# A sample token's page scores: transposed pages and products on TensorE, or products and halving additions on Pool

## The chip, the cores and the metric

The kernel runs on the eight NeuronCores of one Trainium2 chip. All cores run the same program on their own share of the work; nothing is exchanged between them. The metric is the time of the slowest core in microseconds (us). TensorE is called PE, VectorE DVE, ScalarE ACT, GpSimd Pool; SP is the engine that issues most of the DMAs.

## What is computed

One layer of a hybrid decoder: a shared input projection, a gated recurrence beside a differential attention, an output projection, a gated feed-forward part and a gated input embedding, each with its RMS norm. A prompt of 2048 tokens and 8 sample tokens with 512 past positions each (4 pages of 128 rows, found through a page table) go through the same weights. What matters here is the attention of a sample token: for each of 4 heads and 2 components (64 numbers each) its query is multiplied with all 512 cached keys and its own new key, and a softmax follows.

```python
def probs(q, k):
    s = jnp.einsum('bqhd,bkhd->bhqk', q.astype(jnp.float32), k.astype(jnp.float32)) * scale
    return jax.nn.softmax(jnp.where(mask, s, NEG_INF), axis=-1)

w = probs(q1, k1) - lam * probs(q2, k2)
return jnp.einsum('bqhk,bkhe->bqhe', w, v.astype(jnp.float32))
```

## The kernel before

Each core owns 256 prompt queries and one sample token. Three stages follow one another: `project` (five groups of 410 columns through the input projection, the recurrence, keys and values written to a scratch in HBM), `attend` (the attention of the own queries and the sample token) and `feed` (output projection, feed-forward, embedding gate). Each stage gives every engine a program of its own, written out by hand; the engines meet through semaphores, and each engine runs its program strictly in order.

`attend` has eight units, one for each of 4 heads and 2 tiles of 128 queries. In step s PE computes the scores of unit s+1 in two halves (`scores`, L1215), turns the value blocks of the next head (`turn_values`) and the weights of unit s-1 (`turn_weights`, both L1225), and multiplies turned weights with values (`values`, L1246). DVE masks the scores out of PSUM and takes maxima (`masked`, L1097), makes the largest negative (`maximum`, L1105), the ratio of the two softmax sums (`ratios`, L1110) and the difference of the two softmaxes (`combine`, L1117, called softmax_difference in the rows), and splits one chunk of weights (`split_lo`, L287). ACT takes the exponentials (`exponentials`, L991), copies turned blocks out of PSUM (`turned`, L998, `values_taken`, L1004) and rounds the next head's keys (`keys_hi`, L987). Pool subtracts the rounded keys from the keys (`keys_lo`, L966, written to keys_split); PE needs the result for the first unit of a head (`k_lo`).

The sample token's work is strewn between these as `sample(i)`, one numbered piece on each engine. Its key pages come by four indirect DMAs from Pool (L972), its value pages by four more (L974); Pool issues all eight before any `keys_lo` of heads 1 to 3. On PE, `sample(0)` to `sample(3)` transpose the four pages of one head each into the one PSUM bank `sample_ps` (L1255), in steps 1, 2 and 3; ACT copies the bank into pages_k_T after each (L1017), and the next `sample` waits for that copy. `sample(4)` (L1260) computes the score of the new key, DVE copies it into sample_stats (L1122), and `sample(5)` (L1265) computes the 8 x 512 page scores with 512-column products, in step 4. The softmax of the sample (`sample(6)`), the turn of its weights and the products with the value pages follow in steps 5 to 7 and behind the loop.

The order on Pool is the part that a sentence can't show well:

```python
            pool.wait_ge(job_done, N_KEPT * GROUPS)
            pool.wait_ge(k_in, 16)
            for j in range(PAGES):
                pool.indirect_dma_start(pages_k[:, j], None, io["cache_k"], bass.IndirectOffsetOnAxis(ap=idx[:, 1, j:j + 1], axis=0)).then_inc(pk_in, 16)
            for j in range(PAGES):
                pool.indirect_dma_start(pages_v[:, j], None, io["cache_v"], bass.IndirectOffsetOnAxis(ap=idx[:, 1, j:j + 1], axis=0)).then_inc(pv_in, 16)
            for h in range(1, HEADS):
                for half in range(2):
                    keys_lo(h, half)
```

Of the kernel before, what the change touches and what calls it, by code (L numbers as in the profile page):

```python
# [23 lines left out]
P = 128  # L24
# [15 lines left out]
HEADS = 4  # L40
# [137 lines left out]
def build(nc, io):  # L178
    with ExitStack() as stack:
# [22 lines left out]
        q8 = lasting("sample_queries", [P, HEADS, COMP])  # L202
        idx = lasting("page_rows", [P, 2, PAGES], I32)
# [19 lines left out]
        kept_in = [sem(f"weights_in_place_{n}") for n in range(IN_PLACE)]  # L223
        max_done = sem("scores_masked")
        w_hi, w_lo, w_lo_pool = sem("weights_hi"), sem("weights_split"), sem("weights_split_by_pool")
        s_pe, mix_ready = sem("sample_pe"), sem("mixed_ready")
# [33 lines left out]
        def load_kept(sp, n):  # L260
            if n >= C_OUT:
                sp.wait_ge(own_done, n - C_OUT + 1)
            elif n >= N_KEPT:
                sp.wait_ge(job_done, xl_of_last + n - N_KEPT + 1)
            sp.dma_start(in_place(n)[:], io["weights"][n]).then_inc(kept_in[n], 16)
# [8 lines left out]
        def split_hi(act, n):  # L274
            if n < IN_PLACE:
                act.wait_ge(kept_in[n], 16)
# [25 lines left out]
        for b in range(2):  # L302
            if b == 1:
# [39 lines left out]
                w_lo, job_done, own_done, evacuated, own_taken, gl_used, k_of_last)]  # L343
        mix, banks, attention = attend(nc, io, sem, S, ones, ident, eps, nlam, sub08, k_new, v_new, hs, rope, k_f, kk, v_f, vv, mask, v_out, k_raw, v_stage, conv_both, h_both, load_kept, weights, prob, qq, q8, idx, loaded, stored, keys_split, room2,
                     Space(nc, h_at[0], kept_at), kept_at, load_chunk, split_hi, split_lo, blocks, lo_ready, job_done, evacuated, gl_used, s_pe, mix_ready, max_done)
# [31 lines left out]
def project(nc, io, sem, S, small, ones, ident, sp8, half_sp, neg_half_sp, half_b, eps, nlam, sub08, k_new, v_new, h_last, h_both,  # L377
            conv_both, hs, rope, room, hT, squares, x, k_f, kk, v_f, mask, k_raw, v_stage, q_raw, q_swap, q_cos, gl, qq, q8, idx, loaded, stored, keys_split, v_out, load_kept, split_hi, split_lo, split_lo_pool, lo_ready, blocks,
            w_lo, job_done, own_done, evacuated, own_taken, gl_used, k_of_last):
# [18 lines left out]
    with ExitStack() as ctx:  # L398
# [242 lines left out]
        def project_vector(dve):  # L641
# [166 lines left out]
            V.tensor_copy(q[HD:, 1:HEADS * COMP:COMP + 2], q_raw[HD:, :, OWN])  # L808
            dve.wait_ge(q_hi, 1)
# [61 lines left out]
def attend(nc, io, sem, S, ones, ident, eps, nlam, sub08, k_new, v_new, hs, rope, k_f, kk, v_f, vv, mask, v_out, k_raw, v_stage, conv_both, h_both, load_kept, weights, prob, qq, q8, idx, loaded, stored, keys_split, room, own_room, mix_at,  # L871
           load_chunk, split_hi, split_lo, blocks, lo_ready, job_done, evacuated, gl_used, s_pe, mix_ready, max_done):
# [18 lines left out]
    wT = room("weights_T", [P, 4, 512])  # L891

    pages_k = own_room("pages_k", [P, PAGES, HEADS * P])
    pages_v = own_room("pages_v", [P, PAGES, HEADS * P])
    ksT = own_room("pages_k_T", [P, HEADS, PAGES * PAGE])

    with ExitStack() as ctx:
# [12 lines left out]
        s_act, s_dve = sem("sample_act"), sem("sample_dve")  # L910
# [51 lines left out]
        def attend_gpsimd(pool):  # L962
            def keys_lo(h, half):
                pool.wait_ge(k_hi, 2 * h + half + 1)
                k = slice(HALF_KEYS * half, HALF_KEYS * half + HALF_KEYS)
                nc.gpsimd.tensor_tensor(kk[:, 1, k], k_f[:, k], kk[:, 0, k].bitcast(F32), ALU.subtract).then_inc(k_lo, 1)  # L966


            pool.wait_ge(job_done, N_KEPT * GROUPS)
            pool.wait_ge(k_in, 16)  # L970
            for j in range(PAGES):
                pool.indirect_dma_start(pages_k[:, j], None, io["cache_k"], bass.IndirectOffsetOnAxis(ap=idx[:, 1, j:j + 1], axis=0)).then_inc(pk_in, 16)  # L972
            for j in range(PAGES):
                pool.indirect_dma_start(pages_v[:, j], None, io["cache_v"], bass.IndirectOffsetOnAxis(ap=idx[:, 1, j:j + 1], axis=0)).then_inc(pv_in, 16)  # L974
            for h in range(1, HEADS):
                for half in range(2):
                    keys_lo(h, half)

        def attend_scalar(act):
# [58 lines left out]
            for s in range(UNITS):  # L1038
# [13 lines left out]
                if 2 <= s <= 3:  # L1052
                    sample(2 * s - 4)
# [10 lines left out]
                if 2 <= s <= 3:  # L1064
                    sample(2 * s - 3)
# [12 lines left out]
            act.wait_ge(s_pe, 9)  # L1078
# [5 lines left out]
        def attend_vector(dve):  # L1084
# [34 lines left out]
            def sample(i):  # L1119
                if i == 4:  # L1120
                    dve.wait_ge(s_pe, 5)
                    V.tensor_copy(st[:, 0:1], x_ps[0:COMP, 0:1]).then_inc(s_dve, 1)  # L1122
                if i == 5:
                    dve.wait_ge(s_pe, 6)
# [3 lines left out]
                if i == 6:  # L1128

                    dve.wait_ge(s_act, 5)  # L1130
# [6 lines left out]
                if i == 7:  # L1137
                    dve.wait_ge(s_pe, 7)
                    V.reduce_sum(w4[:], x_ps[:, 0:PAGES * COMP].rearrange("p (j h c) -> p j h c", j=PAGES, c=2), axis=AX).then_inc(s_dve, 1)
                if i == 8:  # L1140
                    dve.wait_ge(s_pe, 8)
# [31 lines left out]
            for s in range(UNITS):  # L1173
# [11 lines left out]
                if s == 4:  # L1185
                    sample(4)
# [16 lines left out]
        def attend_tensor(pe):  # L1203
# [101 lines left out]
            for s in range(UNITS):  # L1305
# [9 lines left out]
                if 2 <= s <= 3:  # L1315
                    sample(2 * s - 3)
# [8 lines left out]
                if 1 <= s <= 2:  # L1325
                    sample(2 * s - 2)
                if s == 3:
# [29 lines left out]
def feed(nc, io, sem, S, ones, eps, rope, banks, own_room, room, mix, load_chunk, split_hi, split_lo, blocks, lo_ready, feed_done, down_used, s_pe, mix_ready):  # L1357
# [19 lines left out]
    with ExitStack() as ctx:  # L1377
# [37 lines left out]
        def feed_sync(sp):  # L1415
            sp.wait_ge(s_pe, 8)
# [375 lines left out]
```

## Time and profile before

| | |
|---|---|
| median of 3 runs | 770.67 us (769.21 to 770.89) |
| profiled execution | 770.26 us |
| its span, first to last instruction of the slowest core | 768.4 us |
| spans of the eight cores | 758.1 to 768.4 us |
| busy: PE, DVE, ACT, Pool | 697.4, 485.0, 422.8, 76.9 us |

The profile is of core 2, the slowest. Times in rows count from the start of its span. An engine's idle time in front of an instruction stands in brackets, with what ended it. PEclk is the share of TensorE's full clock of 2.4 GHz that was granted; in detail it is either full or half. The feed-forward stage fills the right half of the span, the projection the left; attention lies between 353 and 478 us.

### The profile page before, as it was taken

To read this page: it belongs to the slowest core of one execution; us is meant where nothing else is said; L and a number is where in the kernel's file an instruction comes from. 1 tells how busy PE (TensorE), PEld (TensorE's weight loads), DVE (VectorE), ACT (ScalarE), POOL (GpSimd) and SP (SyncE) were. 2 spreads that over 40 slices of the span, in tenths; PEclk is the share of its full clock that TensorE was granted. 3 is DMA by queue.
4 is the path that set the end of the run, shared out by engine and by line. 5 is a ranking of instruction groups with operands and counts; after the bars stand their busy time and mean duration, and the time that the engine had idled before them with its cause. 6 is when DMAs were issued, how large, how long until landed. Compare 5 with 4: busy or idle time off the path is not lost.

```text
span 768.4 us, 11296 instructions; the slowest of 8 cores (758.1 to 768.4 us)
## 1 busy us (share of the span) xinstructions
PE 697.4 (91%) x4540; PEld 645.4 (84%) x4540; DVE 485.0 (63%) x695; ACT 422.8 (55%) x638; POOL 76.9 (10%) x43
## 2 busy tenths in 40 slices
PE   3999999999999999897688999988999999999890
PEld 1878989989998999895467689968999999999790
DVE  3879974864954955853875673477566566444743
ACT  5598268359359347532657685535544544544651
POOL 0035103003003000010511200002000000000200
PEclk9999999999999999998689998999999999999996
DMA  8800290290180193275933022333555555555225
GB/s 260 289 4 1 45 165 0 67 205 21 44 165 1 45 164 105 46 189 149 243 100 110 1 83 57 91 115 100 179 189 186 181 183 189 177 185 190 83 83 55
DMA packets 32932, 91.15 MB, mean 119 GB/s; under 512 B 4656, under 2 KB 14128, under 8 KB 31984
## 3 DMA queue, kind: packets, MB, share of 16 engines
q1 hardware_dynamic: 32240, 88.33, 42.7%
q0 software_dynamic: 640, 2.10, 1.0%
q8 instruction: 36, 0.59, 0.3%
q14 instruction: 16, 0.13, 0.1%
HBM read 78.71 MB, written 10.53 MB: 116 GB/s over the span
## 4 chain that ended last, share of the span: by engine, by line
PE 69%; DVE 15%; ACT 8%; DMA 4%; issue 2%; POOL 1%; SPq 1%; POOLq 0%; ACTq 0%; DVEq 0%
PE acc L168 26%; PE scores_ps L168 19%; PE turned L168 10%; PE out_ps L1246 4%; PE scores_ps L1215 4%; DMA x<-x 3%; PE turned L1225 2%; DVE scores L1097 2%; PE gates L830 2%; DVE x L650 1%; DVE normed L656 1%; DVE weights L287 1%; DVE states L694 1%; ACT recurrence_gate L573 1%; ACT states L572 1%
## 5 line engine op out<-in xcount | busy, mean ns | idle before, releaser
L168 PEld LDWEIGHTS acc<-normed,weights_kept 128*128 128x128 f32 x1056 | 192.8, 192 | 17.5 <-issue 5.6
L168 PE MATMUL acc<-normed,weights_kept 128*128 128x410 f32 (+1 forms) x1056 | 201.8, 350 | 5.1 <-DVE weights_kept L287 2.7
L287 DVE TENSOR_TENSOR weights<-weights_raw,weights 128x1024 fp32r<-128x1024 f32 x80 | 97.9, 1225 | 92.4 <-ACT weights L281 92.3
L281 ACT ACTIVATE weights<-weights_raw 128x1024 fp32r<-128x1024 f32 x80 | 84.5, 1058 | 61.6 <-PE scores_ps L168 42.5
L168 PEld LDWEIGHTS acc<-normed,weights 128*128 128x128 f32 x576 | 103.0, 192 | 11.1 <-issue 7.1
L168 PE MATMUL acc<-normed,weights 128*128 128x410 f32 (+1 forms) x576 | 106.4, 345 | 6.2 <-DVE normed L656 5.9
L168 PE MATMUL scores_ps<-normed_own,weights 128*128 128x258 f32 x768 | 93.2, 282 | 0.0
L168 PEld LDWEIGHTS scores_ps<-normed_own,weights 128*128 128x128 f32 x768 | 92.5, 189 | 0.0
L168 PE MATMUL turned<-normed_own,weights 128*128 128x258 f32 x480 | 62.0, 287 | 4.1 <-POOL normed_own L1432 2.7
L168 PEld LDWEIGHTS turned<-normed_own,weights 128*128 128x128 f32 x480 | 59.6, 192 | 6.2 <-issue 3.2
L1097 DVE CUSTOM_DVE_ANT_0 scores<-scores_ps,mask 128x1024 f32<-128x1024 f32 x32 | 37.9, 1222 | 38.1 <-PE scores_ps L1215 37.8
L168 PE MATMUL scores_ps<-feed_forward,weights 128*128 128x258 f32 x396 | 47.8, 282 | 0.0
L168 PEld LDWEIGHTS scores_ps<-feed_forward,weights 128*128 128x128 f32 x396 | 47.6, 189 | 0.0
L1215 PE MATMUL scores_ps<-keys_split,queries 64*128 64x512 f32 x192 | 31.3, 465 | 12.4 <-DVE chunk_maxima L1097 6.7
L510 POOL TENSOR_TENSOR squares<-squares 128x1640 f32<-128x1640 f32 (+1 forms) x8 | 23.5, 2942 | 187.9 <-ACT squares L536 187.6
L663 DVE SCALAR_TENSOR_TENSOR convolved<-xl_behind_its_past,small_constants,convolved 128x410 f32<-128x410 f32 x60 | 38.8, 646 | 2.1
L555 ACT ACTIVATE xl_behind_its_past<-acc 128x410 f32<-128x410 f32 x20 | 10.2, 512 | 51.8 <-PE acc L168 51.6
L1246 PEld LDWEIGHTS out_ps<-values,weights_T 128*128 128x128 f32 x256 | 35.0, 218 | 3.6 <-issue 3.1
L1246 PE MATMUL out_ps<-values,weights_T 128*128 128x128 f32 x256 | 37.4, 306 | 0.2 <-ACT weights_T L998 0.2
L1215 PEld LDWEIGHTS scores_ps<-keys_split,queries 64*128 64x128 f32 x192 | 19.9, 214 | 20.0 <-issue 6.3
L991 ACT ACTIVATE scores<-scores,minus_maximum 128x2048 f32<-128x2048 f32 x16 | 32.0, 2003 | 7.9 <-DVE minus_maximum L1105 7.9
L650 DVE SCALAR_TENSOR_TENSOR x<-x,small_constants,rstd 128x410 f32<-128x410 f32 x40 | 25.0, 693 | 16.8 <-ACT rstd L542 16.6
(241 smaller groups left out, 909.4 us busy)
## 6 DMA issues: line engine op xcount, KB each, us to landing
weights_raw<-weights SPq DMA_DIRECT2D x80, 512.0 KB, 3.7
weights_kept_raw<-weights SPq DMA_DIRECT2D x24, 512.0 KB, 12.1
x<-x SPq DMA_DIRECT2D x20, 410.0 KB, 13.7
scratch_vT<-v_columns SPq DMA_DIRECT2D x20, 205.0 KB, 5.5
scratch_kT<-k_columns SPq DMA_DIRECT2D x5, 820.0 KB, 12.9
keys<-scratch_kT SPq DMA_DIRECT2D x3, 1024.0 KB, 8.1
values_T<-scratch_vT SPq DMA_DIRECT2D x3, 1024.0 KB, 11.8
rope_tables<-rope SPq DMA_DIRECT2D x5, 410.0 KB, 13.9
```

Source lines behind the costliest of these rows:

```text
L168: ins = nc.tensor.matmul(out, lhs(k, a), rhs(k, b), start=first and k == 0 and i == 0, stop=last and k == n - 1 and i == 2)
L281: nc.scalar.activation(kept_slot(n)[:, 0], raw[n % RAWS][:], ACT.Copy).then_inc(w_hi, 1)
L287: nc.vector.tensor_tensor(w[:, 1], whole, w[:, 0].bitcast(F32), ALU.subtract).then_inc(w_lo, 1)
L510: nc.gpsimd.tensor_tensor(a[:, 0:half], a[:, 0:half], a[:, half:2 * half], ALU.add).then_inc(halved, 1)
L650: ins = V.scalar_tensor_tensor(x[g % 2][:, k], x[g % 2][:, k], gain[:, k:k + 1], rstd[:], ALU.mult, ALU.mult)
L663: link(V.scalar_tensor_tensor(y, xpad[:, c, j:j + G], conv_w[:, c, j:j + 1], y, ALU.mult, ALU.add))
L830: ins = T.matmul(gate_ps[h][:, 0:G], gate_w[rows, c], xc[rows, (LC * g + c) % XC], start=True, stop=True)
L991: A.activation(prob[u % 2][:, c], prob[u % 2][:, c], ACT.Exp, bias=nm[:, u % 2, c:c + 1], scale=QSCALE, accum_out=ls[:, u % 2, c:c + 1]).t ...
L1097: V.tensor_tensor_reduce(out=prob[u % 2][:, c, k], in0=s_ps[c][:], in1=mask[:, km], scale=1.0, scalar=-BIG, op0=ALU.add, op1=ALU.max, accu ...
L1215: ins = T.matmul(s_ps[c][:, 512 * n:512 * n + 512], qq[rows, a, h, t * P:t * P + P], kk[rows, b, half * 1024 + 512 * n:half * 1024 + 512 * ...
L1225: ins = T.transpose(wt_ps[n % 2][:, j * P:j * P + P], src[:, (4 * key[2] + j) * P:(4 * key[2] + j + 1) * P], ident[:])
L1246: ins = T.matmul(o_ps, wT[:, part, j * P:j * P + P], vv[:, t], start=t == 0, stop=t == KEYS - 1)
```

## The change

Core of the diff, with what is only bookkeeping left out:

```diff
+        q_new = lasting("sample_q", [P, HEADS])
-        kept_in = [sem(f"weights_in_place_{n}") for n in range(IN_PLACE)]
+        kept_in = [sem(f"weights_in_place_{n}") for n in range(N_KEPT)]
...
+            V.tensor_copy(q_new[:], q_raw[:, :, OWN]).then_inc(q_new_ready, 1)
...
-    ksT = own_room("pages_k_T", [P, HEADS, PAGES * PAGE])
+    prod = own_room("page_products", [P, PAGES, HEADS * P])
...
+            def page_scores():
+                pool.wait_ge(pk_in, 16 * PAGES)
+                pool.wait_ge(s_act, 1)
+                row = q_row[:].rearrange("p (o n) -> p o n", o=1).broadcast_to([P, PAGES, HEADS * P])
+                nc.gpsimd.tensor_tensor(prod[:], pages_k[:], row, ALU.mult).then_inc(s_steps, 1)
+                t = prod[:].rearrange("p j (c d) -> p (j c) d", d=HD)
+                n = HD // 2
+                step = 1
+                while n > 1:
+                    pool.wait_ge(s_steps, step)
+                    nc.gpsimd.tensor_tensor(t[:, :, 0:n], t[:, :, 0:n], t[:, :, n:2 * n], ALU.add).then_inc(s_steps, 1)
+                    n //= 2
+                    step += 1
+                pool.wait_ge(s_steps, step)
+                nc.gpsimd.tensor_tensor(s_tok[:], t[:, :, 0], t[:, :, 1], ALU.add).then_inc(s_pool, 1)
+            keys_lo(1, 0)
+            keys_lo(1, 1)
             pool.wait_ge(job_done, N_KEPT * GROUPS)
-            pool.wait_ge(k_in, 16)
...
-            for h in range(1, HEADS):
-                for half in range(2):
-                    keys_lo(h, half)
+            keys_lo(2, 0)
+            keys_lo(2, 1)
+            page_scores()
+            keys_lo(3, 0)
+            keys_lo(3, 1)
...
             def sample(i):          # ACT
-                if i < HEADS:
-                    act.wait_ge(s_pe, i + 1)
-                    A.activation(ksT[:, i], x_ps[:], ACT.Copy).then_inc(s_act, 1)
+                if i == 0:
+                    act.wait_ge(s_pe, 1)
+                    A.activation(q_row[:], x_ps[:], ACT.Copy).then_inc(s_act, 1)
...
             def sample(i):          # PE
-                if i < HEADS:
-                    pe.wait_ge(pk_in, 16 * PAGES)
-                    wait_if_any(pe, s_act, i)
-                    for j in range(PAGES):
-                        ins = T.transpose(x_ps[:, j * PAGE:j * PAGE + PAGE], pages_k[:, j, i * P:i * P + P], ident[:])
+                if i == 0:
+                    pe.wait_ge(q_new_ready, 1)
+                    for h in range(HEADS):
+                        ins = T.transpose(x_ps[:, h * P:h * P + P], q_new[:, h:h + 1].broadcast_to([P, P]), ident[:])
                     ins.then_inc(s_pe, 1)
                 if i == 4:
-                    pe.wait_ge(s_act, HEADS)
+                    pe.wait_ge(s_act, 1)
...
                 if i == 5:
                     pe.wait_ge(s_dve, 1)
-                    for h in range(HEADS):
-                        ins = T.matmul(x_ps[0:COMP], q8[:, h], ksT[:, h], start=h == 0, stop=h == HEADS - 1)
+                    pe.wait_ge(s_pool, 1)
+                    for j in range(PAGES):
+                        ins = T.transpose(x_ps[0:COMP, j * PAGE:j * PAGE + PAGE], s_tok[:, j * COMP:j * COMP + COMP], ident[:])
                     ins.then_inc(s_pe, 1)
```

The query of the sample token is turned into a row that stands in all 128 partitions (PE, `sample(0)` at the end of step 0; ACT copies it into `q_row` there). Pool multiplies the untransposed pages (a cached row in each partition) with that row, 2048 products per partition, and adds halves until each of the 32 groups of 64 (4 pages, 4 heads, 2 components) is one number. PE turns the 128 x 8 scores of each page into 8 x 128, in place of the 8 x 512 products. `sample(4)` moves from step 3 to step 2 on PE and from step 4 to step 3 on DVE. Pool splits the keys of head 1 before the page loads, and the scores stand between the keys of heads 2 and 3. The counts that other engines wait for are renumbered. The semaphores of the 24 weight loads in place become 12, each used twice.

## Rows read from the trace of the kernel before

**Rows 1.** The page, part 4: shares of the chain that ended last, by engine.

```profile
PE 69%; DVE 15%; ACT 8%; DMA 4%; issue 2%; POOL 1%; SPq 1%; POOLq 0%; ACTq 0%; DVEq 0%
```

**Rows 2.** Stretches: length, busy of PE, PEld, DVE, ACT, POOL; PEclk, DMA share, GB/s.

```profile
372.00:388.00 16.00, 11.53 (x57) 9.14 (x58) 13.89 (x15) 7.23 (x9) 5.33 (x3) 0.57 0.98 260
...
444.00:454.00 10.00, 9.27 (x76) 7.63 (x74) 8.86 (x21) 8.63 (x17) 0.00 (x0) 1.00 0.04 6
...
530.00:720.00 190.00, 189.30 (x1577) 188.84 (x1576) 109.21 (x141) 91.07 (x134) 0.00 (x0) 1.00 0.56 184
...
388.00:393.00 5.00, 4.99 (x41) 4.03 (x39) 4.49 (x9) 3.46 (x6) 0.00 (x0) 1.00 0.65 223
```

**Rows 3.** Timeline, DVE's minus_maximum: start, us, engine, line, operation, tiles, count, [idle].

```profile
371.67 0.24 DVE L1105 TENSOR_SCALAR minus_maximum<-maximum 128x2 f32<-128x2 f32 x1
...
387.92 0.17 DVE L1105 TENSOR_SCALAR minus_maximum<-maximum 128x2 f32<-128x2 f32 x1
...
401.83 0.17 DVE L1105 TENSOR_SCALAR minus_maximum<-maximum 128x2 f32<-128x2 f32 x1
...
416.80 0.17 DVE L1105 TENSOR_SCALAR minus_maximum<-maximum 128x2 f32<-128x2 f32 x1
...
444.18 0.17 DVE L1105 TENSOR_SCALAR minus_maximum<-maximum 128x2 f32<-128x2 f32 x1
...
454.30 0.17 DVE L1105 TENSOR_SCALAR minus_maximum<-maximum 128x2 f32<-128x2 f32 x1
```

**Rows 4.** Timeline of PE in steps 1 to 4: where it stood idle.

```profile
375.09 2.93 PE L1215 MATMUL scores_ps<-keys_split,queries 64*128 64x512 f32 x12 [5.05 <-POOL keys_split L966]
...
395.25 0.63 PE L1255 MATMUL sample_ps<-identity,pages_k 128*128 128x128 f32 x4 [2.26 <-ACT pages_k_T L1017]
...
403.71 0.63 PE L1255 MATMUL sample_ps<-identity,pages_k 128*128 128x128 f32 x4 [1.84 <-ACT pages_k_T L1017]
...
410.93 0.63 PE L1255 MATMUL sample_ps<-identity,pages_k 128*128 128x128 f32 x4 [1.32 <-ACT pages_k_T L1017]
...
418.58 0.34 PE L1260 MATMUL sample_ps<-sample_k,sample_queries 128*8 128x1 f32 x8 [1.75 <-ACT pages_k_T L1017]
...
430.25 3.60 PE L1265 MATMUL sample_ps<-pages_k_T,sample_queries 128*8 128x512 f32 x8 [0.85 <-DVE sample_stats L1122]
```

**Rows 5.** Groups of POOL's instructions by form: count, busy us, mean ns.

```profile
L966 POOL TENSOR_TENSOR keys_split<-keys,keys_split 128x1024 fp32r<-128x1024 f32 x6 | 14.5, 2429 | 47.1 <-ACT keys_split L987 47.1
...
L513 POOL TENSOR_TENSOR rstd<-squares 128x410 f32<-128x410 f32 x4 | 4.5, 1136 | 0.3
```

**Rows 6.** Timelines of POOL, ACT and DVE in steps 0 and 1.

```profile
362.78 1.12 POOL L972 DMA_INDIRECT pages_k<-cache_k,page_rows  x1 [25.17 <-DMA keys<-scratch_kT]
...
372.68 4.67 POOL L966 TENSOR_TENSOR keys_split<-keys,keys_split 128x1024 fp32r<-128x1024 f32 x2
...
366.93 1.06 ACT L987 ACTIVATE keys_split<-keys 128x1024 fp32r<-128x1024 f32 x1
...
379.91 0.60 ACT L998 ACTIVATE weights_T<-turned 128x512 f32<-128x512 f32 x1 [5.10 <-PE turned L1225]
...
372.01 5.37 DVE L1110 SCALAR_TENSOR_TENSOR ratio<-exp_sums,reciprocal_sums,minus_lambda 128x1 f32<-128x1 f32 x1
```

**Rows 7.** Timelines of POOL and DVE, 116 to 123 and 404 to 408 us.

```profile
116.09 5.75 POOL L510 TENSOR_TENSOR squares<-squares 128x1640 f32<-128x1640 f32 x2 [32.52 <-ACT squares L536]
120.52 1.77 DVE L680 SCALAR_TENSOR_TENSOR states<-states,convolved 128x410 f32<-128x410 f32 x1 [5.46 <-ACT decay L577]
121.92 1.13 POOL L513 TENSOR_TENSOR rstd<-squares 128x410 f32<-128x410 f32 x1
...
404.59 2.40 POOL L966 TENSOR_TENSOR keys_split<-keys,keys_split 128x1024 fp32r<-128x1024 f32 x1 [7.52 <-ACT keys_split L987]
...
405.97 1.22 DVE L1097 CUSTOM_DVE_ANT_0 scores<-scores_ps,mask 128x1024 f32<-128x1024 f32 x1 [2.32 <-PE scores_ps L1215]
```

**Rows 8.** DMA issues by line: count, median us to landing.

```profile
pages_k<-cache_k,page_rows POOLq DMA_INDIRECT x4, 11.7
```

More of the change, by code:

```diff
@@ L342, in build @@
                 conv_both, hs, rope, room, hT, squares, x, k_f, kk, v_f, mask, k_raw, v_stage, q_raw, q_swap, q_cos, gl, qq, q8, idx, loaded, stored, keys_split, v_out, load_kept, split_hi, split_lo, split_lo_pool, lo_ready, blocks,
-                w_lo, job_done, own_done, evacuated, own_taken, gl_used, k_of_last)]
+                w_lo, job_done, own_done, evacuated, own_taken, gl_used, q_new_ready, q_new, k_of_last)]
         mix, banks, attention = attend(nc, io, sem, S, ones, ident, eps, nlam, sub08, k_new, v_new, hs, rope, k_f, kk, v_f, vv, mask, v_out, k_raw, v_stage, conv_both, h_both, load_kept, weights, prob, qq, q8, idx, loaded, stored, keys_split, room2,
-                     Space(nc, h_at[0], kept_at), kept_at, load_chunk, split_hi, split_lo, blocks, lo_ready, job_done, evacuated, gl_used, s_pe, mix_ready, max_done)
+                     Space(nc, h_at[0], kept_at), kept_at, load_chunk, split_hi, split_lo, blocks, lo_ready, job_done, evacuated, gl_used, s_pe, mix_ready, max_done, q_new_ready, q_new)
         stages.append(attention)
@@ L871, in attend @@
 def attend(nc, io, sem, S, ones, ident, eps, nlam, sub08, k_new, v_new, hs, rope, k_f, kk, v_f, vv, mask, v_out, k_raw, v_stage, conv_both, h_both, load_kept, weights, prob, qq, q8, idx, loaded, stored, keys_split, room, own_room, mix_at,
-           load_chunk, split_hi, split_lo, blocks, lo_ready, job_done, evacuated, gl_used, s_pe, mix_ready, max_done):
+           load_chunk, split_hi, split_lo, blocks, lo_ready, job_done, evacuated, gl_used, s_pe, mix_ready, max_done, q_new_ready, q_new):
     mix = nc.alloc_sbuf_tensor_at("mixed", [P, KD, 2, NOWN], F32R, offset=mix_at)
@@ L891, in attend @@
     wT = room("weights_T", [P, 4, 512])
+    q_row = room("sample_queries_row", [P, HEADS * P])
+    s_tok = room("page_scores", [P, PAGES * COMP])
     pages_k = own_room("pages_k", [P, PAGES, HEADS * P])
     pages_v = own_room("pages_v", [P, PAGES, HEADS * P])
-    ksT = own_room("pages_k_T", [P, HEADS, PAGES * PAGE])
+    prod = own_room("page_products", [P, PAGES, HEADS * P])
     with ExitStack() as ctx:
@@ L1051, in attend_scalar @@
                     keys_hi(h, 0)
-                if 2 <= s <= 3:
-                    sample(2 * s - 4)
                 exponentials(s, 1)
@@ L1063, in attend_scalar @@
                     out_square(s - 2)
-                if 2 <= s <= 3:
-                    sample(2 * s - 3)
+                if s == 0:
+                    sample(0)
                 if s == 5:
@@ L1120, in sample @@
                 if i == 4:
-                    dve.wait_ge(s_pe, 5)
+                    dve.wait_ge(s_pe, 2)
                     V.tensor_copy(st[:, 0:1], x_ps[0:COMP, 0:1]).then_inc(s_dve, 1)
                 if i == 5:
-                    dve.wait_ge(s_pe, 6)
+                    dve.wait_ge(s_pe, 3)
                     link(V.reduce_max(st[:, 1:2], x_ps[0:COMP], axis=AX))
@@ L1184, in attend_vector @@
                     split_lo(dve, C_OUT + s - 1)
-                if s == 4:
+                if s == 3:
                     sample(4)
@@ L1314, in attend_tensor @@
                     turn_weights(s - 1, 1)
-                if 2 <= s <= 3:
-                    sample(2 * s - 3)
                 if s + 1 < UNITS:
@@ L1324, in attend_tensor @@
                     turn_weights(s - 1, 3)
-                if 1 <= s <= 2:
-                    sample(2 * s - 2)
-                if s == 3:
+                if s == 0:
+                    sample(0)
+                if s == 2:
                     sample(4)
@@ L1415, in feed_sync @@
         def feed_sync(sp):
-            sp.wait_ge(s_pe, 8)
+            sp.wait_ge(s_pe, 5)
             sp.dma_start(xr[:], io["x"][LAST, :, :, OWN_AT:]).then_inc(x_in, 16)
```

17 lines of the change are left out of this document (9 added, 8 removed).

## The prediction

> **What bounds the kernel now.** I read the shares of the chain that ended last first: PE carries 69% of it, DVE 15% and POOL 1% [rows 1]. So what counts is where PE stands still. The stretches come next. The feed-forward stage (530 to 720 us) keeps PE busy for 189.3 of 190 us at full clock; the attention stage (353 to 478 us) does not: in 372 to 388 PE is busy for 11.5 of 16 us, and the granted clock there is 0.57, so most of it at the lower of PE's two levels, 1.2 GHz [rows 2]. The change touches only the attention stage. Since the stage behind it is limited by PE alone, an earlier end of attention should move the end of the kernel by the same amount.
>
> Attention runs in eight steps, one per pair of head and query tile. DVE writes minus_maximum once in each, so the starts of these instructions give the lengths [rows 3]: step 1 takes 387.92 - 371.67 = 16.3 us, step 2 13.9, step 3 15.0, steps 4 and 5 together 27.4, and step 6 10.1. Step 6 has no page transposes and no sample scores, and in 444 to 454 the clock is 1.00 and PE (9.3), DVE (8.9) and ACT (8.6) are all nearly full [rows 2]. I take 10.1 us as the floor of a step. Steps 2 to 5 stand 13.9 + 15.0 + 27.4 - 4 x 10.1 = 15.9 us above it.
>
> Then the PE timeline [rows 4]: in steps 1 to 4 PE stands in front of a sample instruction or of scores that wait for Pool: 5.05 us for keys_split from POOL, then 2.26, 1.84, 1.32 and 1.75 us for ACT's copy of the previous transposed page block, 0.85 us for DVE's sample_stats, behind which the sample scores run 3.60 us.
>
> **Part 1: Pool splits head 1's keys before it issues the page loads.** Before, Pool began the eight indirect loads at 362.78 and only at 372.68 the two splits, although ACT had finished the first half at 366.93 + 1.06 = 368.0 [rows 6]. Now the first split runs at 368.0 and ends by 370.4 (2.43 us, [rows 5]). The scores of unit 2 then wait for the last masking of unit 1, which is done just before 371.67 [rows 3]: they start at about 371.5 and not at 375.09 [rows 4], 3.6 us earlier. In the same place DVE's ratio, a 128x1 instruction, took 5.37 us, to the end of Pool's two splits [rows 6]; with the splits apart this hold goes too, inside the same 3.6 us. Queued behind Pool's new wait are the eight page loads, about 1.25 us each from their starts (362.78 to 372.68 for eight, [rows 6]): they move to about 376 to 386. The pages of K land 11.7 us after issue [rows 8], by about 392; the products start near 400. The V pages are used last of all.
>
> **Part 2: the 16 page transposes and their four copies leave.** The three stalls of 2.26, 1.84 and 1.32 us and four groups of transposes (0.60 us for four, 0.55 of it PE's own) go: 2.26 + 1.84 + 1.32 + 4 x 0.55 = 7.6 us. sample(4) moves a step earlier and waits for one ACT copy long done: its stall of 1.75 us goes, its 0.3 us stays, so 1.75 [rows 4]. Is something else late at once? The scores behind each stall need DVE's maskings two halves back; DVE had then been idle, so these were done. I credit all, 9.4 us. ACT's three copies fewer get no credit.
>
> **Part 3: the sample scores on PE.** Four 512-column products (3.60 us) and the 0.85 us in front of them [rows 4] become four small transposes, priced like the page transposes at 0.55: 3.60 + 0.85 - 0.55 = 3.9 us. sample_stats is copied a step earlier, so nothing on DVE is waited for.
>
> **What is added and hidden.** Four transposes of a broadcast q column stand in step 0, where PE waits for the masking until 371.5 anyway; no row shows a weight load from a broadcast, so 0.5 to 1.2 us, and about 1.5 us of idle time to hide it. ACT's copy of the query row costs 0.60 us, like any 128x512 copy, at a place followed by 5.10 us of ACT idle time [rows 6]. One tiny copy on DVE, while it waits for ACT's rounding of the queries, would cost at most the 0.17 us of minus_maximum [rows 3] uncovered. The shared load semaphores and the 32 bytes of SBUF cost nothing: the earlier load on each semaphore is done a stage before.
>
> Parts 1 to 3 sum to 3.6 + 9.4 + 3.9 = 16.9 us. Steps 2 to 5 give 13.3 of these, less than the 15.9 above the floor, so the floor takes nothing.
>
> **Part 4: Pool's new work, the cost.** Pool's subtractions give the rate: 2.43 us for 1024 elements per partition, 1.14 for 410 [rows 5], so 2.1 ns an element and 0.28 us fixed. The product over 2048 elements: 4.6 (the two splits back to back took 4.67, [rows 6]); the sums over 1024, 512, 256, 128, 64 and 32: 2.4, 1.35, 0.8, 0.55, 0.4, 0.35. Together 10.5 us, plus short gaps for the waits between them. PE wants the result only at the end of step 4, a step later; Pool's own time is hidden there. What isn't hidden is DVE. A DVE instruction with two SBUF inputs does not run while Pool computes: DVE's multiply at 120.52 took 1.77 us, to 122.29, and only the last 0.45 of that lies behind the end of Pool's pair (116.09 + 5.75 = 121.84) [rows 7]. Masking, which reads PSUM and one SBUF tile, is not held: at 405.97 it took 1.22 us beside Pool's split [rows 7]. So softmax_difference, ratio and the weight split are exposed, and PE's turns, ACT's exponentials and the next maximum are queued behind them on DVE.
>
> Place it: Pool's second split of head 2 ended at 404.59 + 2.40 = 407.0, and the product follows, to 411.6. The second softmax_difference of that step stands after two maskings, at 405.97 + 2 x 1.15 = 408.3 [rows 7]: held 3.3 us. While it runs Pool waits; the 1024 sum then meets maskings, and the smaller sums (3.5 us) meet the weight split, minus_maximum, ratio and the next softmax_difference: some 2.7 us. I take 6.0 us, all on the path, since with the stalls of part 2 gone DVE has little slack. Bounds: 2 us if the product falls on maskings; 10.5 if DVE is let in nowhere, as when it waited across both splits. I stay nearer to the first case because the sums are separated by semaphore waits, and in such a gap DVE was let in: its multiply ended at 122.29, before Pool's third sum, begun at 121.92 with 1.13 us [rows 7].
> The Trainium skill's "SBUF — State Buffer" (Who interferes with whom) speaks against the change here: an exclusive lock, and the one who comes second "fully blocks". The trace agrees (1.77 us, 0.45 of it behind Pool's end). Read most strictly, with the whole chain as one holder, it gives the upper bound of 10.5 us, a time near 764.
>
> **The sum.** 16.9 - 6.0 = 10.9 us. The profiled execution took 770.3 us (span 768.4, 1.9 around it), so 759.4; the median of the three runs, 770.67, lies 0.4 above. I forecast 759.5 us.
>
> **Rivals.**
> (a) Slower: the halving sums don't run at the rate of rows 5. They read runs of 32, 16, 8 ... elements out of groups of 64, which no row shows; every extra us holds DVE. At the rows' rate they take 5.9 us. The gain of 16.9 is used up when DVE is held 16.9, which is 10.9 us more Pool time: the sums at 2.8 times the rows' rate. At four times, 17.7 more: 759.4 + 17.7 = 777. For it: all Pool rows are contiguous. Against: Pool takes 2.1 ns an element with two inputs, so it is slow enough that addressing may hide.
> The skill's "GPSIMD Engine Reference" (Performance pitfalls for Q7 kernels) makes reads with steps above 8 bytes about half dearer; on all sums that would be 3 us more, near 762. No row here shows it.
> (b) Smaller gain: loads collide. The page loads now run beside the loads of keys and values of head 2, and the DMA share is still 0.65 in 388 to 393 [rows 2]. The 2 MB of pages at its 223 GB/s are 9 us; if half falls ahead of head 2's keys, step 2 waits about 4.5 us: 764. Against it: the same bytes leave the queue ten us earlier.
> (c) Larger gain: the clock. With PE's 5 us stall gone, the granted 0.57 of 372 to 388 [rows 2] may rise earlier. The 11.5 us of PE work there, at 1.00, would save up to 5 us: 754.
> (d) Nothing: the stalls hide behind another engine, and 770 stays. Against it: step 6 shows the same loop at 10.1.
>
> **How the numbers follow.** Forecast (gain 7 to 16) 0.60; (c) and more 0.12; (b) or the hold's upper bound (gain 1.5 to 7) 0.12; (d) 0.05; (a) 0.11. A measurement can tell about 0.2%, 1.5 us, from no change. Faster 0.60 + 0.12 + 0.12 = 0.84, same 0.05, slower 0.11. The range holds the forecast, most of (c) and most of (b): 751.5 to 767; what it leaves out is (a), (d) and the ends of (b) and (c), about 0.2.
>
> **What would show it.** Step 1 near 12.5 us with scores of unit 2 starting with the masking, not with keys_split; steps 2, 4 and 5 between 10 and 12; step 3 longest, with one softmax_difference of 4 to 6 us beside the product; Pool's seven instructions at 10 to 12 us in sum. Sums of 1024 elements above 4 us would point to (a), PE or ACT waiting for DMA of keys in step 2 to (b), a first half of step 1 at clock 1.00 to (c). I'd be wrong if the steps shrink and the end of attention does not.

## The result and the profile after

The kernel after takes 763.94 us (median of five executions, 760.96 to 779.79) against 770.89 for the kernel before beside it: a ratio of 0.9895 (0.9869 to 0.9921). In a later set it took 758.22 us against 769.65: 0.986 (0.9838 to 0.9882). The forecast was 759.5, range 751.5 to 767. The profiled execution took 763.94 us, with a span of 762.1 on its slowest core, core 5 (core 2 before). Executions in which the cores of one die ran longer at a lower granted clock are left out of every ratio, and of the medians compared further down.

Where the time went is worked out from the timelines of all cores, as starts of the same work, each core counted from its own start; attention's end is the start of the first transpose of heads_out:

| mean of the 8 cores, us | before | after | gain | after, second set | gain |
|---|---|---|---|---|---|
| attention ends | 474.4 | 463.3 | 11.1 | 461.4 | 13.0 |
| norm sums ahead of the feed-forward stage | 501.7 | 491.2 | 10.5 | 489.1 | 12.6 |
| norm sums behind it | 711.7 | 701.8 | 9.8 | 699.1 | 12.5 |
| second store of y issued | 757.0 | 747.5 | 9.4 | 744.8 | 12.1 |
| core ends | 764.3 | 755.9 | 8.4 | 753.6 | 10.7 |
| slowest core ends | 768.4 | 762.1 | 6.3 | 755.5 | 12.9 |

So attention ends as much earlier as forecast, and a part of that is gone by the end. What follows shows core 5 in the order of [rows 1 to 3]: the chain, the stretches and the steps. First the shares of the chain that ended last:

```profile
PE 67%; DVE 17%; ACT 7%; DMA 4%; issue 2%; SPq 1%; POOL 0%; another core or an unknown queue 0%; POOLq 0%; ACTq 0%; DVEq 0%
```

Stretches (columns as in [rows 2]); the attention steps come earlier than before, so the second and third rows lie elsewhere in the work:

```profile
372.00:388.00 16.00, 13.10 (x91) 10.75 (x91) 11.78 (x22) 11.76 (x15) 11.11 (x9) 0.89 0.76 196
388.00:393.00 5.00, 2.27 (x14) 1.72 (x14) 3.57 (x5) 2.97 (x7) 1.30 (x2) 0.86 1.00 338
434.60:444.80 10.20, 9.22 (x76) 7.59 (x75) 9.02 (x22) 8.82 (x18) 0.00 (x0) 1.00 0.01 2
520.00:710.00 190.00, 189.30 (x1578) 188.84 (x1577) 109.47 (x142) 91.00 (x133) 0.00 (x0) 1.00 0.63 185
```

In 372 to 388 TensorE's granted clock is 0.89, where it was 0.57. From 388 to 393 there is a new hole: PE 2.27 of 5 us at a DMA share of 1.00. The feed-forward stage is as before. VectorE's minus_maximum marks the starts of the steps:

```profile
373.22 0.17 DVE L1128 TENSOR_SCALAR minus_maximum<-maximum 128x2 f32<-128x2 f32 x1
384.00 0.17 DVE L1128 TENSOR_SCALAR minus_maximum<-maximum 128x2 f32<-128x2 f32 x1
397.36 0.17 DVE L1128 TENSOR_SCALAR minus_maximum<-maximum 128x2 f32<-128x2 f32 x1
408.61 2.11 DVE L1128 TENSOR_SCALAR minus_maximum<-maximum 128x2 f32<-128x2 f32 x1
...
434.64 0.17 DVE L1128 TENSOR_SCALAR minus_maximum<-maximum 128x2 f32<-128x2 f32 x1
444.77 0.17 DVE L1128 TENSOR_SCALAR minus_maximum<-maximum 128x2 f32<-128x2 f32 x1
```

One core's steps vary, so from here on steps are means of the eight cores:

| us | step 1 | 2 | 3 | 4 | 5 | 6 | 3 to 5 | attention ends: mean, latest core |
|---|---|---|---|---|---|---|---|---|
| before | 14.9 | 13.5 | 14.5 | 13.3 | 13.9 | 10.1 | 41.7 | 474.4, 478.2 |
| after | 10.1 | 11.1 | 13.8 | 11.8 | 10.6 | 10.1 | 36.2 | 463.3, 466.9 |
| after, second set | 10.0 | 11.1 | 14.6 | 10.8 | 10.4 | 10.2 | 35.8 | 461.4, 464.2 |

TensorE's timeline on core 5 (what stood in [rows 4]):

```profile
371.44 0.60 PE L1276 MATMUL sample_ps<-identity,sample_q 128*128 128x128 f32 x4
373.14 1.67 PE L1238 MATMUL scores_ps<-keys_split,queries 64*128 64x512 f32 x12 [1.10 <-DVE chunk_maxima L1120]
397.15 0.34 PE L1281 MATMUL sample_ps<-sample_k,sample_queries 128*8 128x1 f32 x8
423.54 0.60 PE L1287 MATMUL sample_ps<-identity,page_scores 128*8 128x128 f32 x4
```

The scores of unit 2 wait for VectorE and no longer for keys_split, the sample's instructions have no idle time in front, and its scores are 0.60 us instead of 3.60. Core 1 shows the price, as five of the other cores do. First come GpSimd's instructions by form (as [rows 5]), then VectorE's timeline beside them; product and sums run from 397.04 to 410.02:

```profile
L979 POOL TENSOR_TENSOR page_products<-pages_k,sample_queries_row 128x2048 f32<-128x2048 f32 x1 | 4.6, 4571 | 0.0
L985 POOL TENSOR_TENSOR page_products<-page_products 128x1024 f32<-128x1024 f32 x1 | 3.2, 3217 | 0.1
L985 POOL TENSOR_TENSOR page_products<-page_products 128x512 f32<-128x512 f32 x1 | 1.3, 1297 | 0.1
...
L989 POOL TENSOR_TENSOR page_scores<-page_products 128x32 f32<-128x32 f32 x1 | 1.1, 1103 | 0.1
```

```profile
397.29 5.40 DVE L1140 SCALAR_TENSOR_TENSOR softmax_difference<-scores,ratio 128x1024 f32<-128x1024 f32 x1
...
405.13 2.23 DVE L289 TENSOR_TENSOR weights<-weights_kept_raw,weights 128x1024 fp32r<-128x1024 f32 x1
...
407.52 0.45 DVE L1128 TENSOR_SCALAR minus_maximum<-maximum 128x2 f32<-128x2 f32 x1
...
408.07 0.42 DVE L1133 SCALAR_TENSOR_TENSOR ratio<-exp_sums,reciprocal_sums,minus_lambda 128x1 f32<-128x1 f32 x1
408.53 1.40 DVE L1140 SCALAR_TENSOR_TENSOR softmax_difference<-scores,ratio 128x1024 f32<-128x1024 f32 x1
```

Alone VectorE's five instructions take 1.28, 1.22, 0.17, 0.22 and 1.28 us on the same core, so VectorE was held 4.12 + 1.01 + 0.28 + 0.20 + 0.12 = 5.7 us. GpSimd waits in its turn: its last addition lasts 1.10 us here and 0.24 on core 5. On cores 5 and 7 VectorE came first: the product lasted 5.57 us there, and VectorE was held less, some 3.8.

### The profile page after: what moved, and what is told of

It is laid out like the page before. It is cut to its first block, busy times and chain, and to the rows that moved or that the text cites. A ratio compares the mean times of both kernels' runs of the same rounds, so it can differ in the third digit from the quotient of the medians.

```text
span 762.1 us, 11266 instructions; the slowest of 8 cores (750.8 to 762.1 us)
## 1 busy us (share of the span) xinstructions
PE 687.5 (90%) x4524; PEld 638.9 (84%) x4524; DVE 483.6 (63%) x696; ACT 420.6 (55%) x635; POOL 91.8 (12%) x50
## 4 chain that ended last, share of the span: by engine, by line
PE 67%; DVE 17%; ACT 7%; DMA 4%; issue 2%; SPq 1%; POOL 0%; another core or an unknown queue 0%; POOLq 0%; ACTq 0%; DVEq 0%
PE acc L168 26%; PE scores_ps L168 19%; PE turned L168 10%; PE scores_ps L1238 3%; DMA x<-x 3%; PE out_ps L1269 3%; DVE scores L1120 3%; PE turned L1248 2%; PE gates L833 2%; DVE x L652 1%; DVE normed L658 1%; DVE weights L289 1%; DVE states L696 1%; DMA weights_raw<-weights 1%; DVE branch L1601 1%
## 5 line engine op out<-in xcount | busy, mean ns | idle before, releaser
L168 PEld LDWEIGHTS acc<-normed,weights 128*128 128x128 f32 x576 | 102.1, 191 | 11.6 <-issue 7.1
L1238 PE MATMUL scores_ps<-keys_split,queries 64*128 64x512 f32 x192 | 31.1, 462 | 13.3 <-DVE chunk_maxima L1120 12.7
L1269 PE MATMUL out_ps<-values,weights_T 128*128 128x128 f32 x256 | 36.2, 299 | 0.2 <-ACT weights_T L1023 0.2
## 6 DMA issues: line engine op xcount, KB each, us to landing
weights_kept_raw<-weights SPq DMA_DIRECT2D x24, 512.0 KB, 12.1
scratch_kT<-k_columns SPq DMA_DIRECT2D x5, 820.0 KB, 13.6
```

The source lines that it names most:

```text
L168: ins = nc.tensor.matmul(out, lhs(k, a), rhs(k, b), start=first and k == 0 and i == 0, stop=last and k == n - 1 and i == 2)
L1238: ins = T.matmul(s_ps[c][:, 512 * n:512 * n + 512], qq[rows, a, h, t * P:t * P + P], kk[rows, b, half * 1024 + 512 * n:half * 1024 + 512 * ...
L1269: ins = T.matmul(o_ps, wT[:, part, j * P:j * P + P], vv[:, t], start=t == 0, stop=t == KEYS - 1)
```

## Experiments

Each differs from the kernel before or after by what its diff shows. "Pieces" are kernels in which GpSimd's product and first addition are cut into shorter instructions. Where the table has no ratio, the profile alone is used.

| kernel | ratio to before (interval) | step 1 | 2 | 3 | 4 | 5 | attention ends: mean, latest |
|---|---|---|---|---|---|---|---|
| before + order | 1.014 (1.0088 to 1.0192) | 9.9 | 23.8 | 14.9 | 12.5 | 13.9 | 479.9, 482.0 |
| after, loads first | 0.9899 (0.9874 to 0.9923) | 14.9 | 9.8 | 14.5 | 10.6 | 10.2 | 466.1, 468.1 |
| after, no products | 0.978 (0.9759 to 0.9801) | 10.1 | 11.3 | 10.5 | 9.7 | 10.1 | 456.7, 463.5 |
| V pages behind the scores | 0.9861 (0.9833 to 0.9888) | 10.0 | 9.9 | 14.6 | 11.8 | 11.7 | 463.5, 466.3 |
| pieces, with waits | 0.9902 (0.9871 to 0.9933) | 10.2 | 11.1 | 11.6 | 13.7 | 10.9 | 463.2, 466.8 |
| pieces, no waits | none | 10.2 | 11.6 | 11.3 | 13.6 | 10.7 | 462.8, 466.1 |
| pieces, V pages last | 0.9833 (0.9804 to 0.9863) | 10.1 | 9.7 | 11.5 | 13.9 | 10.8 | 461.5, 462.9 |
| V pages last | none | 9.8 | 9.8 | 14.5 | 10.4 | 10.2 | 460.0, 461.6 |
| V pages last, again | 0.9839 (0.9816 to 0.9862) | 10.1 | 9.7 | 14.5 | 10.7 | 10.2 | 460.8, 464.5 |

### Is the order worth its 3.6 us?

Part 1 alone, on the kernel before, and the kernel after without it:

```diff
+keys_lo(1, 0)
+keys_lo(1, 1)
 pool.wait_ge(job_done, N_KEPT * GROUPS)
-pool.wait_ge(k_in, 16)
...
-for h in range(1, HEADS):
+for h in range(2, HEADS):
```

and, in the kernel after,

```diff
-keys_lo(1, 0)
-keys_lo(1, 1)
 pool.wait_ge(job_done, N_KEPT * GROUPS)
+pool.wait_ge(k_in, 16)
...
+keys_lo(1, 0)
+keys_lo(1, 1)
 keys_lo(2, 0)
```

> The kernel before with one part of the change alone: GpSimd splits head 1's keys ahead of the page loads. Measure: the start of the first head transposes (end of attention), mean of the cores, 474.4 us in the kernel before, 463.3 in the kernel after. Theory (part 1 is worth its own 3.6 us, whatever the pages do): 470 to 471 us, step 1 near 11 us; 4.8 us, as the steps of the kernel after would have it, gives 469.6. Rival (the pages now land later and their transposes on TensorE wait for them): TensorE waits at the first page transposes, and the gain is 0 to 2 us (472 to 474).

> The kernel after with the page loads put back ahead of head 1's key splits. Theory (the parts add up): the end of attention moves back by 3.6 to 4.8 us, from 463.3 to 467 or 468 us in the mean, with step 1 near 14 us. Rival (the order matters only while page transposes wait on TensorE): within 1 us of 463.3. A second question: if the page loads, now issued at 377 to 389 us, cause the long step 2 of cores 4, 5 and 7 in the kernel after (12 to 13.7 us against 9.8 on cores 0, 1 and 3), step 2 is near 10 us on all cores here and the move back is smaller, 3 us or less.

Alone, the order loses 5.5 us of attention: step 1 falls to 9.9, but step 2 takes 23.8. The waits of core 0 in 380 to 410 us (engine, line, waited for, total us, times, longest) and the time of the loads of pages_k from issue to landing:

```profile
DVE scores L1099 <- PE scores_ps L1217: 16.4, 4, 10.2
...
PE sample_ps L1257 <- DMA pages_k<-cache_k,page_rows: 8.7, 1, 8.7
```

```profile
DMA to landing us min/median/max: 9.6/10.1/10.4
```

TensorE stands 8.7 us in front of its first page transposes, since the loads issued from 377 us land at 387 to 391. The rival named the wait but not its size; it had expected a gain of 0 to 2 us, and not a loss. With the transposes gone nobody waits for the pages there, and the order is worth 466.1 - 463.3 = 2.8 us (4.7 against the second set): 4.8 in step 1, of which 1.3 come back in step 2. The ratio, 0.9899 without it, can't be told from 0.9895 with it.

### What do GpSimd's products hold?

The product and the six additions are replaced by one copy, so the sample token's page scores are not computed:

```diff
-nc.gpsimd.tensor_tensor(prod[:], pages_k[:], row, ALU.mult).then_inc(s_steps, 1)
...
+nc.gpsimd.tensor_copy(s_tok[:], pages_k[:, 0, 0:PAGES * COMP]).then_inc(s_pool, 1)
```

> The kernel after with GpSimd's product and six sums left out: it copies 32 columns of the first page in their place, so the sample column is not computed rightly. Theory (GpSimd's instructions hold VectorE's two-operand work in SBUF by 3.7 to 5.7 us): step 3 falls from 14 us to 10.1, softmax_difference is 1.3 us everywhere, and the end of attention comes 4 to 6 us earlier, 457.5 to 459.5 us in the mean. Rival (the held time lies beside TensorE work that is due anyway): 0 to 2 us earlier, with TensorE or ScalarE as the releaser in step 3.

Attention ends 6.6 us earlier (4.6 against the second set), steps 3 and 4 together take 20.2 instead of 25.6 us, and the ratio is 0.978. The theory held: 6.6 us lies above the 4 to 6 expected and 4.6 within, both about as long as the hold, so the hold lies on the path.

Does it help to cut the work, so that VectorE waits for a piece?

```diff
-nc.gpsimd.tensor_tensor(prod[:], pages_k[:], row, ALU.mult).then_inc(s_steps, 1)
+for j in range(PAGES):
+    wait_if_any(pool, s_steps, step)
+    nc.gpsimd.tensor_tensor(prod[:, j], pages_k[:, j], q_row[:], ALU.mult).then_inc(s_steps, 1)
+    step += 1
```

The first addition is cut in two in the same way; the second kernel lacks the waits between pieces.

> The kernel after with GpSimd's product in four instructions, one for each page, and its first halving addition in two, each waiting for the one before. Theory (VectorE is let in where GpSimd waits between two instructions, so what holds it is the longest instruction and not the sum): the longest softmax_difference of step 3 falls from 5.4 to 2.6 us or less, step 3 from 14 to 12 us, and the end of attention comes 1 to 3 us earlier than 463.3 us. Rival (held time is GpSimd's work, however it is cut): the pieces hold several of VectorE's instructions instead, 5.7 us in sum as before, and the end of attention stays within 0.7 us.

> As the kernel with the pieces, without a wait between the four products nor between the two halves of the first addition. Theory (VectorE gets in only where GpSimd waits): the four products of about 1.15 us hold softmax_difference for all of them, so that it lasts 5.4 us on the cores on which the first of them starts before it, and the end of attention is within 1 us of 463.3. Rival (VectorE gets in at the end of any GpSimd instruction): as with the waits, the longest softmax_difference 2.6 us or less.

VectorE on core 5 of the pieces with waits:

```profile
397.91 2.24 DVE L1143 SCALAR_TENSOR_TENSOR softmax_difference<-scores,ratio 128x1024 f32<-128x1024 f32 x1
...
403.03 2.06 DVE L289 TENSOR_TENSOR weights<-weights_kept_raw,weights 128x1024 fp32r<-128x1024 f32 x1
...
405.25 1.02 DVE L1131 TENSOR_SCALAR minus_maximum<-maximum 128x2 f32<-128x2 f32 x1
...
406.37 1.24 DVE L1136 SCALAR_TENSOR_TENSOR ratio<-exp_sums,reciprocal_sums,minus_lambda 128x1 f32<-128x1 f32 x1
407.64 2.40 DVE L1143 SCALAR_TENSOR_TENSOR softmax_difference<-scores,ratio 128x1024 f32<-128x1024 f32 x1
```

My theory fell. Each of five instructions is now held about 0.8 to 1.1 us, 4.8 in sum, step 3 gains what step 4 loses, and attention ends where it did (463.2). And the waits aren't what lets VectorE in: without them, on core 0, softmax_difference took 2.25 us beside four products back to back:

```profile
397.88 2.25 DVE L1142 SCALAR_TENSOR_TENSOR softmax_difference<-scores,ratio 128x1024 f32<-128x1024 f32 x1
```

So an instruction of GpSimd holds VectorE to its own end, and the next one then stands behind VectorE (the second of these four products lasted 2.28 us, the others 1.27 to 1.28). Cutting moves the hold; it shrinks it only from 5.7 to 4.8 us, and the end of attention doesn't move.

### Step 2 and the loads of the V pages

The four V loads move behind the page scores, in the first kernel; in the others, with and without pieces, behind the last split:

```diff
-for j in range(PAGES):
-    pool.indirect_dma_start(pages_v[:, j], ...
 keys_lo(2, 0)
 keys_lo(2, 1)
 page_scores()
 keys_lo(3, 0)
 keys_lo(3, 1)
+for j in range(PAGES):
+    pool.indirect_dma_start(pages_v[:, j], ...
```

> The kernel after with the four loads of pages_v issued behind the page scores and not right behind those of pages_k. Theory (at 376 to 390 us the page loads lie on the full DMA queues, and instruction fetches or semaphores on cores 4, 5 and 7 come late by 2 to 5 us): step 2 falls from 12 to 13.7 us to 10 to 11 on these cores, and the end of attention comes 1 to 2 us earlier in the mean. Rival (the late arrivals have to do with the keys and weights that are loaded there, or with pages_k): step 2 stays at 12 us or more on cores 4 to 7, and the end of attention within 0.5 us of 463.3.

> The kernel with the pieces and their waits, and with the four loads of pages_v moved behind GpSimd's last key split. Theory (the gains of the pieces and of step 2 without those loads, which was 9.9 us in place of 11.1, add up): the end of attention 2 to 4 us earlier than 463.3 us, the time 758 to 762 us. Rival (what step 2 gains comes back in steps 4 and 5, which took 11.8 and 11.7 us with the loads late, against 11.8 and 10.6): the end of attention where the pieces alone put it, and the loads, issued near 424 us, still land ahead of TensorE's use of them near 445.

> The kernel after with the four loads of pages_v behind GpSimd's last key split and the product whole again. Theory (the 757.6 us of the kernel with pieces and late loads came from the loads alone: GpSimd's held time was the same 5 to 6 us however it was cut): step 2 about 9.7 us on all cores, steps 3 to 5 together 36 to 38 us, the latest end of attention 462 to 465 us, the time 757 to 761 us. Rival (the pieces do matter once the loads are out of step 2): the time that of the kernel after, 762 to 766 us.

> The kernel with the loads of pages_v last once more, since its first set of runs gave no interval; its profiled execution took 756.0 us with the latest end of attention at 461.6 us. Theory (the loads alone make the difference, through step 2 and the slowest core): 756 to 759 us, 4 to 7 us below the kernel after on the same chip. Rival (those 756 us were an execution in which no core fell behind by chance): 761 to 765 us, as the kernel after.

> The kernel after once more, beside the next one on the same chip. It took 763.9 us, 0.9895 of the kernel before (0.9869 to 0.9921). If that is its level, it takes 761 to 765 us again.

In all six profiles that have the new order without page transposes and issue the V loads right behind those of K, at 381 to 392 us, step 2 is 11.1 to 11.6 us in the mean; in the four with later V loads and the one with earlier loads it is 9.7 to 9.9. A core on which it was worst, core 1 of the pieces without waits (step 2: 16.4 us), waits in 380 to 400 us:

```profile
ACT weights_T L1025 <- remote: 8.7, 2, 7.1
...
DVE scores L1122 <- remote: 5.2, 1, 5.2
PE out_ps L1271 <- issue: 4.4, 1, 4.4
```

Three engines stand at once and then go on. "Remote" is a wait that ended with an event for which the trace names no instruction of this core, "issue" is time in which the engine waited for nothing that the profile shows. But the semaphores that ScalarE and VectorE wait for are TensorE's own, and by the trace's semaphore events TensorE's increments come late: at 385.76 us for transposes recorded as ended at 379.97, and at 388.09 for scores recorded as ended at 382.00 (recorded ends of matmuls are modelled). TensorE's next products wait in turn for ScalarE's copy. So it is TensorE, or its signals, that fell some 6 us behind. That the V loads at this time cause it is shown, since step 2 is short wherever they lie elsewhere; by which way isn't. Instructions fetched late through full DMA engines are a guess: one packet of each of the two instruction queues lies in that stretch, which fits, and proves nothing.

Behind the scores is a bad place for these loads. Step 2 is short again, but steps 4 and 5 take 11.8 and 11.7 us: GpSimd's split of head 3 now starts at 414.86, and meets VectorE's weight split and minus_maximum, which take 2.70 and 2.34 us (core 4):

```profile
414.86 2.37 POOL L971 TENSOR_TENSOR keys_split<-keys,keys_split 128x1024 fp32r<-128x1024 f32 x1
```

```profile
415.61 2.70 DVE L289 TENSOR_TENSOR weights<-weights_kept_raw,weights 128x1024 fp32r<-128x1024 f32 x1
...
418.42 2.34 DVE L1128 TENSOR_SCALAR minus_maximum<-maximum 128x2 f32<-128x2 f32 x1
```

So step 2 came out as expected and the end of attention (463.5) didn't.

Last of all the loads cost nothing that shows: they land 3.6 us after issue, and attention ends at 460.0 and 460.8 us. With pieces the ratio is 0.9833, without them 0.9839, so no effect of the pieces shows. But the expected 4 to 7 us below the kernel after weren't there: the median is 755.96 us beside 758.22, 2.3 us less, since the kernel after came out at 758.2 and not at the 761 to 765 expected of it, and the latest core ended attention at 464.5 against 464.2. The ratios, 0.9839 (0.9816 to 0.9862) and 0.986 (0.9838 to 0.9882), overlap, so whether the later V loads gain anything in the time isn't decided.

### What becomes of the gain at the end of the kernel

In both kernels each store of y is cut to one of its eight planes, so most of y is not written:

```diff
-sp.dma_start(io["y"][:, :, span], z[:, :, span]).then_inc(y_out, 16)
+sp.dma_start(io["y"][:, 0:1, span], z[:, 0:1, span]).then_inc(y_out, 16)
```

> The kernel before with each of the two stores of y cut to one of its eight planes, so that most of y is not written. In the kernel before, 4.9 to 10.1 us pass from the issue of the second store to the end of a core: 5 where the two neighbouring cores (0 and 1, 2 and 3, and so on) issue it 7 us apart, 9 to 10 where they issue it less than 1 us apart. Theory (stores of neighbours that meet share their way): with an eighth of the bytes all cores end 3 to 5 us after the issue, the difference between near and far neighbours is gone, and the time falls by 4 to 6 us. Rival (the length of the end is a fixed cost, whatever the bytes): it stays at 5 to 10 us.

> The same cut in the kernel after, where the second store was issued at 750.5 us at the latest (760.4 before) and the cores ended 5.7 to 11.7 us later. Theory (what attention gains is given back where the stores of y meet): the time with the cut lies 9 to 11 us below the kernel before with the cut, against 6.9 us without. Rival (the gain is lost ahead of the stores, in the loads of weights behind attention): the difference with the cut is 5 to 7.5 us.

With the cut every core ends 2.0 to 2.5 us after the issue of its second store, near neighbours or not. With the whole of y, over the twelve profiles that have it, the end lasts 9.7 us (7.8 to 11.8) where neighbours issue within 1 us of each other (32 cores), 7.6 us (4.9 to 9.9) where they are 1 to 6 us apart (52 cores) and 5.2 us (4.9 to 5.5) where they are more than 6 us apart (12 cores). The DMA view fits this; GB/s in 40 equal slices of the window and the landing of the two stores, for core 4 of the kernel before (749 to 759 us, its neighbour 7 us later) and core 5 of the kernel after (746.4 to 763 us, its neighbour 0.2 us away):

```profile
GB/s 0 0 0 0 0 0 33 141 274 295 289 293 283 287 209 14 12 0 0 0 0 21 285 295 289 291 295 300 287 67 0 0 0 0 0 0 0 0 0 0
...
y<-branch SPq DMA_DIRECT2D x1, 520.0 KB, 4.8
```

```profile
GB/s 0 0 20 226 280 246 93 85 81 83 86 64 69 160 84 99 76 88 90 85 89 79 81 68 80 69 59 16 6 4 0 0 0 0 0 0 0 0 0 20
...
y<-branch SPq DMA_DIRECT2D x1, 520.0 KB, 10.9
```

Alone a core writes at some 290 GB/s; beside its neighbour it starts at 230 to 280 for about 1 us and then writes at some 80. This part of the theory holds. The part on times isn't decided: with the cut the ratios are 0.9919 (0.9890 to 0.9949) and 0.9835 (0.9789 to 0.988), and after lies 763.5 - 756.6 = 7.0 us below before by medians, within the rival's 5 to 7.5; the two profiles lie 761.9 - 752.8 = 9.1 apart, inside mine. Each interval is over 4 us wide. Within the two profiles with the cut, the latest core ends attention 477.4 - 466.7 = 10.7 us earlier and the slowest core keeps 9.1 of these; with the whole of y it kept 6.3 of 478.2 - 466.9 = 11.3. So in the profiles the stores take most of what the slowest core loses, but not all of it.

## Why the prediction was right, and where it was wrong

**What bounds the kernel.** The floor holds: step 6 takes 10.1 us before and after. Steps 1, 2, 4 and 5 came within 1.7 us of it. That attention gained 11.1 us in the mean where 10.9 were forecast is in part luck: the order was worth 2.8 us and not 3.6, the rest 8.3 and not 7.3, and the two misses offset each other.

**Part 1 (3.6 us).** Measured from the start of the scores of unit 0 (353.38 before, 355.09 after), the scores of unit 2 start at 375.09 - 353.38 = 21.7 and at 373.14 - 355.09 = 18.05: 3.66 us earlier on these two cores, 3.2 in the mean of all. Step 1 as a whole gained 4.8 in the mean and is 10.1 long, not 12.5, with the granted clock at 0.89 instead of 0.57: the same twelve products of unit 2 took 2.93 us in [rows 4] and 1.67 here. Rival (c) was true in part, and I had it as an alternative, not as a term; that the clock makes up the whole of the rest isn't shown. Two steps failed. "The parts sum": part 1 by itself costs 5.5 us of attention, since only part 2 takes away the one who waits for the pages. And the page loads were moved at no cost: the pages of K did land in time, but the V loads, dismissed as "used last of all", cost 1.3 us in step 2 (9.8 to 11.1), on single cores up to 4. Rival (b) had the place right and the waiter wrong: the waits listed there name no load of head 2's keys.

**Parts 2 and 3 less part 4 (13.3 - 6.0 = 7.3 us).** With the old order attention ends 474.4 - 466.1 = 8.3 us earlier; adding back the 4.6 to 6.6 of the products, parts 2 and 3 are worth 12.9 to 14.9.

**Part 4.** The hold was 5.7 us against 6.0, the product met the second softmax_difference of step 3 (5.40 us, in the 4 to 6 named), on six cores of eight. The seven instructions take 12.5 us in sum, over a span of 13.0, and not 10 to 12, since GpSimd waits for VectorE in between. The rate of the sums is that of contiguous work: 1.30 us for 512 elements against 1.35; rival (a) falls. One reason given was wrong: VectorE doesn't need a semaphore wait of GpSimd's to be let in, the end of any of its instructions does. And two SBUF inputs aren't the condition: minus_maximum, with one, was held too (2.11 us on core 5 instead of 0.17).

The Trainium skill's "SBUF — State Buffer" (Who interferes with whom) has the second of the two wait for the whole instruction that holds the ports; the traces agree in that unit (5.40 us beside a product of 4.57, 2.24 beside pieces), so the strict reading with the whole chain as one holder is out. The Trainium skill's "GPSIMD Engine Reference" (Performance pitfalls for Q7 kernels) makes wide steps dearer. The last addition, the only one whose innermost reads have them, took 0.24 us for 32 elements on core 5, where 64 elements took 0.29: too short to tell. The five sums before it, to which the prediction applied the price as well, cost no more than contiguous work.

**The end.** "An earlier end of attention should move the end of the kernel by the same amount" is the step that failed by most. Of 11.1 us in the mean 1.3 are gone by the end of the feed-forward stage, 0.4 more at the second store, 1.0 in the stores: 8.4; the slowest core gained 6.3. In the second set it was 10.7 of 13.0, and 12.9 on the slowest core. The last second store is issued 9.9 us earlier (760.4 on core 0 before, 750.5 on core 5 after). But core 0 had its neighbour 7.7 us away and ended 4.9 us later; cores 4 and 5 issue 0.2 us apart and end 11.6 and 11.8 us later. Which pair is last, and how close its cores are, looks like chance, and with it on which side of 759.5 the time falls: 763.9 once and 758.2 once, with ratios whose intervals overlap (0.9869 to 0.9921 and 0.9838 to 0.9882). Of the 1.3 us lost ahead of the last stage, 0.6 go between attention and the feed-forward stage. The other 0.7 go with TensorE's granted clock: in 491 to 702 us of the kernel after, cores 0, 1, 2, 4 and 6 have 0.97 to 0.98 and take 210.2 to 212.5 us from one norm sum to the other, cores 3, 5 and 7 have 0.99 to 1.00 and take 209.5 or 209.6. The weights don't explain it: their median landing time is 4.7 us on core 5, which lost nothing there, and 3.5 on core 2, which lost most.

## What to carry to other kernels

Work moved from TensorE to GpSimd is paid on VectorE. The price is the part of GpSimd's running time that VectorE's work from SBUF to SBUF meets, here 5.7 us beside instructions of 12.5 in sum; cutting GpSimd's work into pieces only spreads it. A reordering that frees one engine delays whatever was issued first: price every transfer that it pushes back, by itself and in company. With paired cores, follow a gain up to the last store, core by core, before writing it into the time.

## What the runs showed of the hardware that was not expected

A store of 520 KB takes 4.8 us when the neighbouring core is quiet and 8 to 11 us when it stores too: 290 GB/s against 80 to 110 for each after the first microsecond, so both together then move less than one alone. The Trainium skill's "HBM Reference" (Specifications (TRN2)) lets two streaming cores keep about 358 GB/s each; these stores, in 2080 packets for 1.06 MB (some 510 bytes each), stay far below, and the measurement decides here. And with the DMA engines full, ScalarE and VectorE stood for 5 to 7 us, waiting for increments of TensorE's that came some 6 us after the recorded ends of its matmuls.
